# Attention logits of token tiles 2 and 3 issued for two heads at a time in a two-layer hybrid decoder

### What is the reference?

```python
def one_block(inp):
    qb, qib, wb, qpos = inp
    ...
    _, sel = lax.top_k(score, top_k)
    valid = sel <= qpos[None, :, None]
    k_sel = jax.vmap(lambda kk, ii: kk[ii])(k, sel)
    v_sel = jax.vmap(lambda vv, ii: vv[ii])(v, sel)
    logits = jnp.einsum('bthd,btkhd->bthk', qb.astype(f32), k_sel.astype(f32)) * (d ** -0.5)
    logits = jnp.where(valid[:, :, None, :], logits, -jnp.inf)
    p = jax.nn.softmax(logits, axis=-1)
    return jnp.einsum('bthk,btkhd->bthd', p, v_sel.astype(f32))
```

### What does the change do?

For slots 8 to 15 the logits are issued in even slots only, for pairs k and k + 1, into banks 2 and 3. The issue waits until the maximum of pair k - 1 is done; before, the logits of pair k waited for the maximum of pair k - 2. Odd slots issue no logits.

```diff
+                def two_logits(m):
+
+                    c, h = divmod(m, AH)
+                    pe.wait_ge(*c_max(L, m))
+                    for i in range(2):
+                        q = slice(HD * i, HD * i + HD)
+                        pe.matmul(dots(m + i)[:, 0:width[c]], aq[q, h // 2, c * P:(c + 1) * P], ak[q, h // 2, 0:width[c]],
+                                  start=True, stop=True).then_inc(c_qk.sem, 1)
+
...
-                    if k < N_PAIRS:
+                    if EARLY <= k < 4 * AH:
+                        if k % 2 == 0:
+                            two_logits(k)
+                    elif k < N_PAIRS:
                         logits(k)
```

### What does the profiler show before the change?

The page is one execution under the profiler, slowest core; times in us unless marked ns, Lnnn a source line. Parts: engine busy times, 40 slices in busy tenths (PEclk is TensorE's granted clock), DMA queues, the critical chain, the costliest instruction groups (busy, mean ns, idle before and its releaser), DMA issues. The chain is left out here.

```text
span 2829.6 us, 36052 instructions
## 1 busy us (share of the span) xinstructions
PE 2705.1 (96%) x12868; PEld 2175.8 (77%) x12868; DVE 1829.3 (65%) x2886; ACT 1115.9 (39%) x2094; POOL 1227.8 (43%) x776
## 2 busy tenths in 40 slices
PE   7999999999799999999989999999997999999997
PEld 5677877778588888888766788777785888888886
DVE  4479865583766566666654798545738656666666
ACT  4336434573523222333333364336744322233323
POOL 1228410340656544565433284103316654466545
PEclk9999999899899999999999999998998999999999
DMA  4103310433111211111330123105231121111113
GB/s 134 45 23 90 112 60 25 141 90 112 38 60 47 73 45 44 46 58 59 128 102 23 31 91 111 60 18 155 90 111 39 53 67 45 44 51 53 59 59 127
DMA packets 186881, 199.30 MB, mean 70 GB/s; under 512 B 19312, under 2 KB 162800, under 8 KB 186496
## 3 DMA queue, kind: packets, MB, share of 16 engines
q1 hardware_dynamic: 180992, 176.63, 20.1%
q10 hardware_dynamic: 5760, 20.97, 1.9%
HBM read 158.78 MB, written 38.80 MB: 70 GB/s over the span
## 5 line engine op out<-in xcount | busy, mean ns | idle before, releaser
L2178 POOL TENSOR_TENSOR ring_lo<-ring_sum,ring_hi 128x512 fp32r<-128x512 f32 x212 | 318.9, 1519 | 500.8 <-ACT ring_hi L2259 500.8
L2395 PE MATMUL ps<-form_hi,ring_hi 128*128 128x512 f32 x1232 | 484.3, 393 | 27.2 <-issue 14.5
L2395 PE MATMUL ps<-form_lo,ring_hi 128*128 128x512 f32 x1232 | 482.5, 392 | 0.0
L2395 PE MATMUL ps<-form_hi,ring_lo 128*128 128x512 f32 x1232 | 482.2, 391 | 0.0
L901 PE MATMUL ps<-act_hi,whi 128*128 128x512 f32 x960 | 395.9, 412 | 9.2 <-ACT smr L441 8.4
L2259 ACT ACTIVATE ring_hi<-ring_sum 128x512 fp32r<-128x512 f32 x212 | 132.7, 633 | 641.1 <-DVE ring_sum L2464 641.1
L901 PE MATMUL ps<-act_lo,whi 128*128 128x512 f32 x960 | 379.2, 395 | 0.0
L901 PE MATMUL ps<-act_hi,wlo 128*128 128x512 f32 x960 | 379.2, 395 | 0.0
L2507 DVE TENSOR_TENSOR yacc<-yacc,ps 128x1024 f32<-128x1024 f32 x176 | 214.8, 1220 | 243.4 <-PE ps L2421 243.4
L1316 DVE TENSOR_SCALAR_CACHE_REDUCE ties<-score,kth 128x384 uint8<-128x384 f32 (+5 forms) x396 | 348.4, 942 | 4.8
L604 POOL TENSOR_TENSOR wlo<-raw,whi 128x1024 fp32r<-128x1024 f32 x56 | 137.1, 2448 | 408.7 <-ACT whi L646 408.7
(11 more groups left out here) (323 smaller groups left out, 4731.3 us busy)
## 6 DMA issues: line engine op xcount, KB each, us to landing
raw<-in_w_in SPq DMA_DIRECT2D x56, 512.0 KB, 3.8
ff_raw<-in_w_gate SPq DMA_DIRECT2D x22, 1024.0 KB, 5.4
ff_raw<-in_w_up SPq DMA_DIRECT2D x22, 1024.0 KB, 5.3
ff_raw<-in_w_down SPq DMA_DIRECT2D x22, 1024.0 KB, 5.1
proj_scratch<-stage ACTq DMA_DIRECT2D x40, 512.0 KB, 2.7
wc<-proj_scratch SPq DMA_DIRECT2D x14, 1280.0 KB, 6.7
xmid_scratch<-xres SPq DMA_DIRECT2D x16, 512.0 KB, 2.6
resid<-xmid_scratch SPq DMA_DIRECT2D x16, 512.0 KB, 6.4
```

Source lines behind the costliest of these rows:

```text
L2178: pool.tensor_tensor(flat_form(ring_lo[slot]), src, flat_form(ring_hi[slot]).bitcast(F32), ALU.subtract)\
L2395: mm = pe.matmul(ps[:, PRODUCT_BANK[i], :], w[:, k], a[:, k], start=(k == 0 and m == 0), stop=(k == 3 and m == 2))
```

### How long did it take before?

| what | value |
|---|---|
| median of 3 runs | 2828.58 us (2825.28 to 2828.79) |
| the profiled execution | 2831.39 us |
| its span | 2829.6 us |
| TensorE busy in the span | 2705.1 us (96%) |
| VectorE busy | 1829.3 us (65%) |
| TensorE busy from 401.75 to 432.00 us (first layer, pairs 8 to 15) | 30.25 us of 30.25 |
| VectorE busy in the same stretch | 15.43 us |
| ScalarE busy in the same stretch | 13.34 us |

### What happened to the run time?

Run time stayed within half a per cent, down by 0.47%.

The changed kernel takes 2813.74 us (median of 5 runs, 2812.14 to 2818.54), the kernel before 2828.58 us (5 runs, 2823.68 to 2831.69). The ratio is 0.9953, with a 95% interval of 0.9932 to 0.9973, so the kernel is faster by 14.8 us or 0.5%. A second measurement, with 5 other runs of the change and 16 of the kernel before, gave 2810.14 against 2830.75 us, ratio 0.9936 (0.9922 to 0.9950).

The account below looks back on a forecast made before the run. TensorE was taken to bound the slots of token tiles 2 and 3. One layer gains 2 x 0.94 + 2 x 1.15 = 4.2 us, two layers 8.4 us, less perhaps 1 us; predicted 2820.5 us, range 2816 to 2826.

Parts of the forecast that it names:

- That TensorE sets the pace in the slots: Slots of token tiles 2 and 3: TensorE is busy throughout, VectorE's maxima wait for it, so removed TensorE work shortens the stage.
- That the second head costs nearly nothing beside the first: Logits pairs: two heads on two row halves last like the indexer's four passes, 0.92 and 1.13 us against 0.91 and 1.12.
- The size of the restart: Each removed logits stretch also saves an estimated 0.1 us, since the first projection matmul after it lasts 0.50 rather than 0.39 us.
- That the new wait ends in time: Pair issue: the previous head's maximum, 0.55 us long for head 9, should finish before logits 10, coming about 1 us earlier.
- That the gain reaches the end unchanged, less perhaps 1 us: Behind the slots: the following stage starts on TensorE too, so the 8.4 us should reach the end, less perhaps 1 us.

Follow-up runs that it names:

- two kernels: The changed kernel with both heads read from rows 0 to 63: 2818.84 us; the changed kernel with each pair issued twice: 2818.95 us.
- a kernel 3.0 us longer in each layer: The kernel before, with the logits of pairs 9, 11, 13 and 15 issued twice: 2832.43 us, ratio 1.0008 (0.9999 to 1.0018).

### Why the prediction missed

The kernel became faster as forecast, by 14.8 us where 8.1 us had been predicted (2820.5 us, range 2816 to 2826; measured 2813.7). The main cause of the gain is the one predicted: on TensorE, which is busy throughout the slots of token tiles 2 and 3 (pairs 8 to 15), the odd head's logits no longer take a stretch of their own. That gives 4.6 us in each layer (29.96 to 25.4 us, in both layers), 9.2 us in all. The rest, by the estimate below some 5 us, is granted TensorE clock, and it is what took the time out of the range.

- **That TensorE sets the pace in the slots** was right. It was busy 25.39 us of 25.39 in the changed slots and waited for no engine there.
- **That the second head costs nearly nothing beside the first** was right. Two heads take 0.85 us where one took 0.84 (384 columns), and 1.06 where one took 1.05 (512). The halves of the rows do it: with both heads read from the same half, the pair took 1.49 and 1.91 us, and the layer saved 1.6 us instead of 4.6. The Trainium skill, page "TensorE: Matmul & The Clock Gate", section "Part 3: Packing small matmuls — row/col tiling", says that matmuls on different row groups of the array run at the same time; these numbers agree for two groups of 64 rows in fp32.
- **The size of the restart**, the time lost to the switch that goes away with each removed stretch of logits, estimated at 0.1 us, was too small. With the logits gone an odd slot went from values to projection in 0.64 us instead of 1.66: 1.02 us saved, 0.84 of logits and 0.18 of switching. Hence 9.2 us instead of 8.4.
- **That the new wait ends in time** (a pair waits for the maximum of the head just before it) was right. The maximum of pair 9 ended 1.3 us before the logits of pair 10 were issued.
- **That the gain reaches the end unchanged, less perhaps 1 us**, failed, and is the step that missed. It took all work behind the slots as lasting as before. The stage behind the attention (from its last output turning to the first product of the feed-forward), with not one instruction changed, took 207.1 and 204.4 us at a granted clock of 0.93 and 0.94 in the trace of before, and 204.5 and 199.9 us at 0.94 and 0.97 in that of after. The span follows the mean granted clock by 2.2 us for each 0.001 on average. The kernel before alone spread over 23 us in 58 runs, from 0.979 (2812.7 us on average) to 0.970 (2832.6 us), so three runs of it say little of the next.

The changed kernel's ten runs had a mean clock of 0.9759, the kernel before's 58 runs 0.9735; 0.0024 at 2.2 us for each 0.001 is 5.3 us. At equal clock the two differ by 10.0 +- 1.8 us, in agreement with the 9.2 us direct. How the 14.8 us themselves divide is an estimate: the clocks of the five runs of the kernel before that stand in that comparison were not recorded, and the five of the changed kernel had a mean of 0.9748. That the clock part is not chance alone is supported by where the low clocks were: 44 of 58 runs of the kernel before were at 0.973 or lower, and 1 of 10 with the change. With the order in pairs but the old length of the slots (pairs repeated until the stretch was 30.1 us) it was 7 of 12, and the time was that of before, ratio 0.9997 (0.9977 to 1.0017). With the same order and 1.6 us less in each layer it was 0 of 20 in two kernels. So the order in pairs alone does not raise the clock.

Whether it goes with how early the later work starts is not shown. The counts above fit that, but two readings do not: a kernel 3.0 us longer in each layer kept the clock of before (0.9732), and with the pairs in the first layer only, the second layer's stage behind the attention started 7.0 us earlier than in the trace of before and took 207.4 us at 0.93, 3.0 us more than there. How the clock is decided stays open. The Trainium skill, same page, section "What's actually happening" in Part 1, says that the number of matmuls at the low clock at a kernel's start changes from run to run of one kernel, with the phase of a free-running window. That different runs of one program meet different clocks is what the 58 runs show, here in the middle of the kernel; that a phase is the reason was not tested.

The forecast had everything of the direct gain but 0.8 us. What it lacked was the term for the clock of a stage that the change does not touch, both in its sum and in the width of its range.

### What carries over to other kernels?

When TensorE is the bottleneck and a matmul contracts over 64 rows, look for an independent one on the other 64 rows, and issue them back to back: the second was nearly free here, and a switch between kinds of work was saved too. Here the two also wrote to different PSUM banks; whether that matters was not tried. Read the price from a place in the same trace that already does it. Before a gain below 1% is credited to a change, compare stages in the two traces and spans at equal granted clock: time that moved in a stage without changed instructions, and in step with its granted clock, is the clock's. It need not stay: the kernel with the order of the change and the old length had lost it again.

### What did the runs show of the hardware?

- One program that runs on a single core spread over 23 us (2810.5 to 2833.4 us of span in 58 runs), roughly in step with the mean granted clock (0.979 to 0.970). The first layer's stage behind the attention took 199.5 us in one trace of the changed kernel, with 10.2 us at the lower clock level, and 204.5 us with 23.9 us in another.
- Two more fp32 passes of 384 columns on the same rows cost 0.65 us, of 512 columns 0.86 us, though the first two take 0.84 and 1.05 us from their start to that of the next work. The difference of 0.2 us, and another 0.18 us that goes when the logits leave a slot, are read here as the price of switching from transposes to logits and on to the projection; no run separates the two switches.
- Adding 3.0 us of TensorE work to each layer made the kernel slower by less than 6.0 us, +3.5 +- 1.7 us at equal mean clock. It was not found where the rest went.
